# Candidate sums and their sixteen best made head by head during the query projection, and early blocks spread anew

### Which function is being tuned?

```python
q = (xb @ w_pq).reshape(PEER_BLOCK, PEER_HEADS, 2, D_KEY // 2)
s = jnp.einsum('thpd,hpnd->thpn', q, sub_keys).astype(jnp.float32)
s_top, i_top = lax.top_k(s, PEER_TOPK)
cand = s_top[:, :, 0, :, None] + s_top[:, :, 1, None, :]
cidx = i_top[:, :, 0, :, None] * N_KEYS + i_top[:, :, 1, None, :]
...
f_s, f_pos = lax.top_k(cand, PEER_TOPK)
e_idx = jnp.take_along_axis(cidx, f_pos, axis=-1)
g = jax.nn.softmax(f_s, axis=-1).astype(xb.dtype)
act = jax.nn.gelu(jnp.einsum('thkd,td->thk', peer_u[e_idx], xb))
return jnp.einsum('thk,thkd->td', g * act, peer_v[e_idx])
```

### Which lines change?

The candidate sums and their 16 best leave `choose` and become `head_tops(h)`, which handles one head for all five tiles (four where HALF has no rows in that head). For the first six heads it runs right behind the second of the head's two `sub_tops`; heads 6 and 7 follow after block 15. Results stay in `best` and `place_of`. Of the 32 early blocks, 19 instead of 23 stand ahead of the rounds, a half is laced in after every 8 rounds instead of 16, and one block stands behind the last tile's rounds. The choices of tile 0 are transposed after 28 halves instead of 34, and the exponentials' places follow.

```diff
@@
+HEADS_IN = 6
...
-EARLY_FRONT, EARLY_AFTER = 23, (6, 0, 0)
-
-TURN_AT = 34
-LACE = 16
+EARLY_FRONT, EARLY_AFTER = 19, (6, 0, 1)
+
+TURN_AT = 28
+LACE = 8
 GATE_AT = EARLY_FRONT - 5
 GATHER_AT = (38, 46, 54, 62, 70, 78)
...
-        cand2 = at("cand2", [P, PH, NCAND + 2], B + 65536)
-        o = B + 73728
+        best = at("best", [P, PH, NPT, TOPK], B + 53248)
+        place_of = at("place_of", [P, PH, NPT, TOPK], B + 55808, U32)
+        cand = at("cand", [P, NPT, NCAND], B + 58368)
+        cand2 = at("cand2", [P, NPT, NCAND + 2], B + 59392)
+        o = B + 76352
...
-            early_activations(0, 8)
+            early_activations(0, 6)
             exponentials(FULL)
-            early_activations(8, 18)
+            early_activations(6, 13)
             exponentials(HALF)
-            early_activations(18, 28)
+            early_activations(13, 20)
             exponentials(0)
-            early_activations(28, TURN_AT)
+            early_activations(20, TURN_AT)
             gathering_h2()
             transposed(0)
-            early_activations(TURN_AT, TURN_AT + 4)
+            early_activations(TURN_AT, TURN_AT + 2)
             exponentials(1)
-            early_activations(TURN_AT + 4, early_by(-1))
+            early_activations(TURN_AT + 2, early_by(-1))
...
                 if r == ROUNDS - 1:
-                    early_activations(n0, n0 + 7)
+                    early_activations(n0, n0 + 4)
                     exponentials(2)
-                    early_activations(n0 + 7, n1)
+                    early_activations(n0 + 4, n1)
...
+            def head_tops(h):
+                s1, s2 = top[:, :, 2 * h], top[:, :, 2 * h + 1]
+                for a0 in range(5):
+                    v.tensor_tensor(cand[:, :, START[a0]:START[a0] + ROW[a0]], s2[:, :, 0:ROW[a0]],
+                                    s1[:, :, a0:a0 + 1].to_broadcast([P, NPT, ROW[a0]]), ALU.add)
+                for i in range(2):
+                    v.tensor_tensor(cand[:, :, START[5] + i:START[8]:2], s1[:, :, 5:8],
+                                    s2[:, :, i:i + 1].to_broadcast([P, NPT, 3]), ALU.add)
+                step(v.tensor_tensor(cand[:, :, START[8]:NCAND], s1[:, :, 8:16], s2[:, :, 0:1].to_broadcast([P, NPT, 8]), ALU.add))
+                top16([(best[:, h, t], place_of[:, h, t], cand[:, t], cand2[:, t, 0:NCAND])
+                       for t in range(NPT) if t != HALF or h % 2])
+            v.memset(top[:, HALF], 0.0)
             step(v.memset(found_i[:].bitcast(F32), 0.0))
             for b in range(HP):
                 sub_tops(b)
+                if b % 2 and b // 2 < HEADS_IN:
+                    head_tops(b // 2)
             dve.wait_ge(s["top1"], HP)
+            for h in range(HEADS_IN, PH):
+                head_tops(h)
 
             shared = ps[:, 2, :].rearrange("p (c n) -> p c n", c=4)
             starts = consts[:, C_START:C_START + TOPK]
@@ -1761,12 +1780,12 @@
 
             def choose(t):
 
-                lists = top[:, t].rearrange("p (h q) a -> p h q a", q=2)
+                fin, pos = best[:, :, t], place_of[:, :, t]
                 ids = top_f[:, t].rearrange("p (h q) a -> p h q a", q=2)
                 nh = PH
                 if t == HALF:
                     nh = PH // 2
-                    lists, ids = lists[:, 1::2], ids[:, 1::2]
+                    fin, pos, ids = fin[:, 1::2], pos[:, 1::2], ids[:, 1::2]
                 ns = nh * TOPK
 
                 def by_head(x):
@@ -1774,19 +1793,8 @@
 
                 first, second, place, offset = (shared[:, c, 0:ns] for c in range(4))
                 number, start = (ps[:, 3, i * SLOTS:i * SLOTS + ns].bitcast(U32) for i in range(2))
-                s1, s2 = by_head(first), lists[:, :, 1]
-                step(v.tensor_copy(s1, lists[:, :, 0]))
-                for a0 in range(5):
-                    out = cand[:, 0:nh, START[a0]:START[a0] + ROW[a0]]
-                    v.tensor_tensor(out, s2[:, :, 0:ROW[a0]], s1[:, :, a0:a0 + 1].to_broadcast([P, nh, ROW[a0]]), ALU.add)
-                for i in range(2):
-                    v.tensor_tensor(cand[:, 0:nh, START[5] + i:START[8]:2], s1[:, :, 5:8],
-                                    s2[:, :, i:i + 1].to_broadcast([P, nh, 3]), ALU.add)
-                step(v.tensor_tensor(cand[:, 0:nh, START[8]:NCAND], s1[:, :, 8:16], s2[:, :, 0:1].to_broadcast([P, nh, 8]), ALU.add))
-                top16([(fin[:, h], pos[:, h], cand[:, h], cand2[:, h, 0:NCAND]) for h in range(nh)])
-
-                v.tensor_tensor(by_head(diff[:, 0:ns]), fin[:, 0:nh],
-                                fin[:, 0:nh, 0:1].to_broadcast([P, nh, TOPK]), ALU.subtract).then_inc(s["fsub"], 1)
+                v.tensor_tensor(by_head(diff[:, 0:ns]), fin,
+                                fin[:, :, 0:1].to_broadcast([P, nh, TOPK]), ALU.subtract).then_inc(s["fsub"], 1)
 
...
-                step(v.tensor_copy(by_head(place), pos[:, 0:nh]))
+                step(v.tensor_copy(by_head(place), pos))
```

More of the change, by code:

```diff
@@ L278, in small @@
             return at(name, shape, o - n, dt)
-        cand = small("cand", [P, PH, NCAND])
-        fin = small("fin", [P, PH, TOPK])
-        pos = small("pos", [P, PH, TOPK], U32)
         num_f = small("num_f", [P, SLOTS])
```

### What did one profiled run look like?

The page is one execution under the profiler, slowest core; times in us unless marked ns, Lnnn a source line. Parts: engine busy times, 40 slices in busy tenths (PEclk is TensorE's granted clock), DMA queues, the critical chain, the costliest instruction groups (busy, mean ns, idle before and its releaser), DMA issues.

```text
span 1840.1 us, 28295 instructions
## 1 busy us (share of the span) xinstructions
PE 1744.9 (95%) x9464; PEld 1495.9 (81%) x9464; DVE 1418.4 (77%) x2771; ACT 679.0 (37%) x956; POOL 823.9 (45%) x629
## 2 busy tenths in 40 slices
PE   7799899999999999898999999999999999999995
PEld 1699853468599888888889899898988999899894
DVE  2622714443677898989898989889899999999997
ACT  1222233332321455677433333333333333333333
POOL 1113310011133456788655555554655555555554
PEclk9899989999999999999999999999999999999997
DMA  8222203331421443557999999999999999999992
GB/s 290 74 69 66 89 19 115 115 92 69 137 70 42 139 158 112 225 189 283 339 395 399 397 393 367 387 370 380 382 358 393 376 385 370 382 379 369 388 335 87
DMA packets 169445, 459.35 MB, mean 250 GB/s; under 512 B 14048, under 2 KB 71280, under 8 KB 167696
## 3 DMA queue, kind: packets, MB, share of 16 engines
q1 hardware_dynamic: 110272, 224.36, 34.9%
q0 software_dynamic: 57360, 208.72, 29.5%
q10 hardware_dynamic: 1728, 25.17, 3.3%
HBM read 423.24 MB, written 34.68 MB: 249 GB/s over the span
## 4 chain that ended last, share of the span: by engine, by line
PE 84%; DVE 9%; ACT 4%; POOL 1%; DMA 1%; issue 1%; ACTq 0%; DVEq 0%; POOLq 0%
PE ps L646 83%; ACT piece L1129 3%; DVE tmp L1499 0%; DMA consts_sb<-consts 0%; DVE stats L1985 0%; PE ps L894 0%; POOL e_lo L594 0%; DMA w_raw<-peer_uT 0%; DVE y_tok L1983 0%; DVE ps L1803 0%; DVE x0T L1478 0%; DVE hit L1813 0%; DVE hit L1800 0%; DVE hit L1802 0%; DVE hit L1815 0%
## 5 line engine op out<-in xcount | busy, mean ns | idle before, releaser
L646 PE MATMUL ps<-act_hi,w_hi 128*128 128x384 f32 (+1 forms) x1480 | 474.1, 320 | 19.6 <-DVE act_lo L1508 11.9
L646 PE MATMUL ps<-act_hi,w_lo 128*128 128x384 f32 (+1 forms) x1480 | 470.0, 318 | 0.0
L646 PE MATMUL ps<-act_lo,w_hi 128*128 128x384 f32 (+1 forms) x1480 | 469.7, 317 | 0.0
L597 POOL DMA_INDIRECT gath<-peer_v,idx x192 | 257.3, 1340 | 207.0 <-DVE f_full L1897 159.4
L597 POOL DMA_INDIRECT gath<-peer_u,idx x192 | 250.4, 1304 | 198.3 <-DVE act L1892 165.6
L646 PE MATMUL ps<-v_hi,ga_lo 128*128 128x512 f32 x768 | 300.9, 392 | 0.0
L646 PEld LDWEIGHTS ps<-act_hi,w_hi 128*128 128x128 f32 x1480 | 280.3, 189 | 25.2 <-issue 16.5
L646 PE MATMUL ps<-v_lo,ga_hi 128*128 128x512 f32 x768 | 300.6, 391 | 0.0
L646 PE MATMUL ps<-v_hi,ga_hi 128*128 128x512 f32 x768 | 299.0, 389 | 0.0
L646 PEld LDWEIGHTS ps<-act_lo,w_hi 128*128 128x128 f32 x1480 | 280.1, 189 | 4.1
L646 PEld LDWEIGHTS ps<-act_hi,w_lo 128*128 128x128 f32 x1480 | 280.1, 189 | 0.0
(11 more groups left out here) (277 smaller groups left out, 2732.0 us busy)
## 6 DMA issues: line engine op xcount, KB each, us to landing
w_raw<-peer_uT SPq DMA_DIRECT2D x128, 512.0 KB, 7.3
v_raw<-peer_v SPq DMA_DIRECT2D x96, 512.0 KB, 9.7
w_raw<-ada SPq DMA_DIRECT2D x48, 512.0 KB, 3.4
dense_gates<-piece ACTq DMA_DIRECT2D x12, 2048.0 KB, 6.5
g_in<-dense_gates SPq DMA_DIRECT2D x31, 768.0 KB, 15.7
w_raw<-peer_v SPq DMA_DIRECT2D x32, 512.0 KB, 7.4
w_raw<-w_in SPq DMA_DIRECT2D x17, 512.0 KB, 3.3
w_raw<-w_pq SPq DMA_DIRECT2D x16, 512.0 KB, 3.5
```

Of the source, the lines that this page charges most:

```text
L597: pool.indirect_dma_start(out=gath[:, u % GB, :], out_offset=None, in_=table, in_offset=bass.IndirectOffsetOnAxis(ap=idx12[:, par, u:u + 1 ...
L646: return nc.tensor.matmul(out, lhsT, rhs, start=start, stop=stop)
```

### How long did it take before?

| | before |
|---|---|
| median of 3 runs | 1842.34 us (1841.26 to 1843.33) |
| profiled execution, time | 1841.99 us |
| profiled execution, span | 1840.1 us |
| TensorE busy (PE) | 1744.9 us, 95% |
| VectorE busy (DVE) | 1418.4 us, 77% |
| ScalarE busy (ACT) | 679.0 us, 37% |
| GpSimd busy (POOL) | 823.9 us, 45% |
| chain that ended last | PE 84%, DVE 9%, ACT 4%, POOL 1%, DMA 1%, issue 1% |

### What was predicted before the run?

TensorE is never idle for long, so the change can win only its waits on VectorE, ScalarE and GpSimd. The sum 13 - 10 + 1, about 4 us won, gave 1838.5 us, range 1832 to 1844.

### Faster or slower?

New time over old: 1.0052, so slower.

The changed kernel takes 1850.82 us (1850.39 to 1852.92 in 5 runs) against 1841.99 us before (now also 5 runs), a ratio of 1.0052 with a 95% interval of 1.0039 to 1.0065: slower by about 9 us. The profiled execution has a span of 1849.0 us, 8.9 us more than before.

A forecast was written before the change was run, and what follows sets the result against it.

The forecast's parts named there:

- the two halves behind the last rounds: Behind the last gate rounds, where TensorE waited 3.40 us on GpSimd for the first weights: two halves cost next to nothing.
- the first term: Front, up to the first gate round: rounds begin at about 710 us instead of 723, 13 us earlier.
- The work of one head on VectorE: VectorE in the projection: 4.7 us a head, about 28 us for six, exceeding their slack by some 8 us.
- FULL's differences: VectorE, start of choosing: reaches them at about 633 us instead of 628.8.
- Tile 0's choices: VectorE, front: ready at about 683 us, where TensorE took them up at 692.7 us before.
- The end of the projection: TensorE late in the projection: stalls 1 to 2 us, as six heads exceed VectorE's slack.
- The wait at the exponentials: Front: ScalarE sits at FULL's exponentials, and TensorE waits about 5 us after eight halves.
- The laced halves: Between gate rounds: twelve matmuls cost 1.7 us, so six more halves cost 10 us.
- The strongest way to the other side: Projection held up by 8 us, stall at the exponentials, laced halves at full 2.2 us: about 1848 us.

### Why was the prediction wrong?

The forecast was 1838.5 us, and the time is 1850.8 us. The sum was 13 us won in front, that is up to the first gate round, 10 us paid for six laced halves (a half is twelve early matmuls; laced, it stands between gate rounds), and 1 us more won, for which the forecast names no source; the two halves behind the last rounds were to cost next to nothing. The step that failed is the first term: the rounds began 1.3 us earlier counted from the first scores, TensorE's first products of queries and keys (225.6 us instead of 226.9), although eight halves, 17.6 us of TensorE at 2.2 us each, had left the front.

- **The main cause: TensorE stood still in front, twice, for VectorE.** The last scores came 119.5 us after the first instead of 112.1, and the differences of tile FULL, with which VectorE starts its choices and for which ScalarE's exponentials wait, 142.9 us after the first scores instead of 132.4. With the new exponential places ScalarE waited 5.2 us for those differences and held back the copies for TensorE's ninth half, a hole of 5.3 us. Behind both holes TensorE ran at a granted clock of 0.50 (1.2 GHz) for a few microseconds while busy, which cost some 4 us by an estimate from its matmul counts at either clock. The 7.4 us at the end of the projection, the hole and the clock make some 17 us, about what the front failed to win (17.6 less 1.3). With the exponentials placed later the rounds began 4.5 us earlier, with five heads instead of six in the projection 4.2 us earlier; with five heads, later exponentials and sums from PSUM together, and two more halves left in front, 11.4 us earlier.
- **The work of one head on VectorE (candidate sums and their 16 best) was sized too small.** 4.7 us a head were estimated from a part of `choose` that did eight lists at a time in 7.7 us. A clean head with five lists took 5.27 us (527.50 to 532.77), and five sums that met a GpSimd subtraction took 1.01 to 1.39 us instead of 0.19 to 0.23, together some 5 us over the eight heads. FULL's differences came 6.3 us later than forecast, 142.9 us after the first scores instead of 136.6 (633 less 496.4). Tile 0's choices, the release that the new spread was made for, came at 687.2 instead of the forecast 683 us, 691.7 us before; so even with later exponentials TensorE waited 4.1 us for them. The sums in `choose` had their first list in PSUM, and none of them took over 0.29 us. With one input from PSUM for two heads the differences came 2.6 us earlier.
- **The end of the projection was sized too small.** 1 to 2 us were forecast from the total excess, and 7.4 us came. TensorE can absorb VectorE's lag only while there is another projection between two scores. The last two scores have none between them, so the lag of heads that VectorE had not worked off stood there in full: of the 5.4 us that TensorE waited for VectorE in the projection, all but 0.3 us fell on these two (3.7 us the longer one), and the low clock came on top. With five heads the last scores came after 113.2 us.
- **The wait at the exponentials came out right by luck.** The forecast had TensorE wait about 5 us after eight halves, and it waited 5.3 us, ScalarE 5.2 us. But FULL's differences came 6.3 us later than forecast, and the eight halves began about as much later, because the projection ended 7.4 us late and not 1 to 2; the two errors cancel in the wait. In truth both delays came, one behind the other, and the low clock behind each was left out of the sum.
- **The laced halves were right.** 1.7 us each were forecast; with six more of them and no block at the end the rounds and what stands between them took 8.8 to 9.3 us longer, about 1.5 us each.
- **The two halves behind the last rounds were wrong in their way.** Forecast to cost next to nothing; the first weights were released 3.4 us later with them than without. GpSimd makes the last half's low part before it makes that of the weights. The dense groups gave 1.5 to 2.4 us of it back.

The strongest way to the other side named in the forecast, 1848 us by a held-up projection, a stall at the exponentials and dear laced halves, is what happened in its first two parts. The price of the laced halves was not needed for it. That the time could have been won is shown by the kernel with five heads in the projection, the exponentials after 12, 20 and 26 halves, three heads' sums from PSUM, 20 blocks in front and none at the end: 1836.77 us, 0.9970 of the kernel before (0.9959 to 0.9982). Neither half of the change does it alone: the new spread of the early blocks (with the exponentials' new places) alone took 1849.24 us, the candidate part head by head alone 1849.45 us, and that faster kernel with the old spread of the early blocks 1841.94 us, as before.

### What carries over to other kernels?

Work moved into the idle time of another engine's stage has to fit with its lag, not only with its sum: at the stage's end, where the producer has nothing left to run ahead with, the whole lag becomes a wait. When a producer gets later, the places in other engines' program order that wait for it have to move along, since ScalarE standing 5.2 us before one small exponential cost TensorE 5.3 us and then its clock. The new spread paid only together with the earlier release that it is made for; each was worth nothing or less by itself here.

### What did the hardware show that was not expected?

Contention between VectorE and GpSimd does not appear as a wait. It is part of the instruction's own duration: the group of the sums in the changed kernel reads

```profile
L1758 DVE TENSOR_TENSOR cand<-top x40: 161/176/1387, 508.4 to 633.5; 128x80 f32<-128x80 f32 x8, 128x40 f32<-128x40 f32 x8, 128x25 f32<-128x25 f32 x8, 128x20 f32<-128x20 f32 x8
```

with a maximum eight times its median. The median mixes widths, so the fair comparison is with the clean sums of the same width: 0.23 us at the widest. Five of the 40 sums took 1.01 to 1.39 us, and each of the five overlaps a GpSimd subtraction, so one meeting cost 0.8 to 1.2 us. The Trainium skill, page "SBUF — State Buffer", section "Who interferes with whom", states that a VectorE instruction with two SBUF inputs contends with a GpSimd instruction that reads SBUF. The traces here agree: with two heads' sums taking one input from PSUM, those took 236 ns at most, beside GpSimd subtractions too, and the sums with both inputs from SBUF up to 1410 ns.
